# A layer stack's gating stage: running gate sums read back from memory as rows, z units issued back to back, and the gating product summed by quarters

### What does this kernel compute?

```python
h = x * (1.0 + sc1) + sh1                     # adaLN; the context tokens likewise
proj = h @ w_in[l]                            # q, k, v, z, gating columns ab, ...
ab = proj[..., OFF_AB:OFF_HY].reshape(b, n, 2, 2, DN_HEADS)
g = -jnp.exp(a_log) * jax.nn.softplus(ab[..., 0, :] + dt_bias)
beta = jax.nn.sigmoid(ab[..., 1, :])
...
g = lax.cumsum(chunks(g), axis=3)             # running sum in chunks of 64 tokens
decay = jnp.exp(jnp.where(tril, g[..., :, None] - g[..., None, :], -jnp.inf))
m = jnp.where(strict, jnp.einsum('bhncd,bhnmd->bhncm', kb, k) * decay, 0.0)
attn = jnp.einsum('bhncd,bhnmd->bhncm', q, k) * decay
...
o = rms_norm(o_dn, norm_w) * jax.nn.silu(z)
```

### What was edited?

The gating product is issued in four parts of four channel tiles, each as soon as its quarter of hT is modulated, two of them inside the adaLN loop; its weights are loaded right behind hT. The running sums gcum (tokens on partitions) are transposed on TensorE, copied to SBUF, written to memory, and read back with each row broadcast over 64 partitions (grow, two buffers). VectorE subtracts gcum from those rows in one operation for each tile. The products gx and the sums L594 are gone. One z unit is projected ahead of the transposes and the other eleven behind them; ScalarE evacuates two z units before each tile's exponentials and the last four after them.

```diff
@@ memory and arena
+        decay_scr = dram("decay_scr", 4, 2, HD, CH)
...
-        gx = area(G0 + 2048, HD, CH)
+        gcT = area(G0 + 512, TOK)
+        grow = [area(at, HD, CH) for at in (G0 + 2048, R0 + 28672)]
@@ sync
             sp.dma_start(hT, a["xcT"]).then_inc(sem("x_in"), 16)
+            sp.dma_start(w_ab, a["w_ab"]).then_inc(sem("wab_in"), 16)
...
-            sp.dma_start(w_ab, a["w_ab"]).then_inc(sem("wab_in"), 16)
@@ tensor
+            def gating_columns(i):
+
+                pe.wait_ge(sem("h_done"), 8 * i + 8)
+                if i == 0:
+                    pe.wait_ge(sem("wab_in"), 16)
+                for k in range(4 * i, 4 * i + 4):
+                    m = mm(bank[5][0:CH, :], w_ab[:, k, :], hT[:, k, :], start=(k == 0), stop=(k == KT - 1))
+                return m
+
...
+                if i > 1:
+                    gating_columns(i - 2)
                 ada_turn(i - 1)
...
             ada_turn(3)
+            gating_columns(2)
+            gating_columns(3).then_inc(sem("abT_ready"), 1)
...
-            pe.wait_ge(sem("wab_in"), 16)
-            pe.wait_ge(sem("h_done"), 32)
-            for k in range(KT):
-                m = mm(bank[0][0:CH, :], w_ab[:, k, :], hT[:, k, :], start=(k == 0), stop=(k == KT - 1))
-            m.then_inc(sem("abT_ready"), 1)
...
+            z_project(1, 0, 1)
+            pe.wait_ge(sem("gating_step"), 8)
             for t in range(4):
-                pe.wait_ge(sem("gx_done"), t + 1)
-                if t == 0:
-                    pe.wait_ge(sem("gating_step"), 7)
-                else:
-                    pe.wait_ge(sem("xm_done"), 4 * t)
-                for b in range(4):
-                    m = mm(bank[4 + b][:, :], const("blockones"), gx.rearrange("p h i -> p (h i)")[:, b * N1:(b + 1) * N1],
-                           start=True, stop=True)
-                m.then_inc(sem("gb_ready"), 1)
-                if t < 3:
-                    z_project(t + 1)
+                m = nc.tensor.transpose(bank[5][0:HD, t * P:(t + 1) * P], gcum[:, t, :], const("ident"))
+            m.then_inc(sem("gating_mm"), 1)
+            z_project(1, 1, 4)
+            z_project(2)
+            z_project(3)
@@ scalar
-            z_evac(0)
+            z_evac(0, 4)
...
             for t in range(4):
+                z_evac(4 + 2 * t, 6 + 2 * t)
                 lat = t < 2
                 act.wait_ge(sem("xmask_done"), t + 1)
...
-                if t < 3:
-                    z_evac(t + 1)
+            z_evac(12, 16)
@@ vector
+            dve.wait_ge(sem("gating_mm"), 5)
+            v.tensor_copy(gcT[0:HD, :], bank[5][0:HD, :]).then_inc(sem("decay_turned"), 1)
...
-                if t:
-                    dve.wait_ge(sem("gb_ready"), t)
-                for d, tri in ((0, "tri_f"), (1, "tri_b")):
-                    m = tt(gx[:, d * H:(d + 1) * H, :],
-                           g_tok[:, t, d * H:(d + 1) * H].unsqueeze(2).broadcast_to([P, H, CH]),
-                           const(tri).unsqueeze(1).broadcast_to([P, H, CH]), ALU.mult)
-                m.then_inc(sem("gx_done"), 1)
-                dve.wait_ge(sem("gb_ready"), t + 1)
+                dve.wait_ge(sem(f"decay_in{t % 2}"), 32 * (t // 2) + 32)
                 if t:
                     dve.wait_ge(sem("exp_done"), t)
-                for b in range(4):
-                    m = tt(xm[:, 8 * b:8 * b + 8, :], bank[4 + b][:, :].rearrange("p (h i) -> p h i", h=8),
-                           gcum[:, t, 8 * b:8 * b + 8].unsqueeze(2).broadcast_to([P, 8, CH]), ALU.subtract)
-                    m.then_inc(sem("xm_done"), 1)
-                dve.wait_ge(sem("xm_done"), 4 * t + 4)
+                tt(xm, grow[t % 2], gcum[:, t, :].unsqueeze(2).broadcast_to([P, HD, CH]), ALU.subtract).then_inc(sem("xm_done"), 1)
+                dve.wait_ge(sem("xm_done"), t + 1)
@@ gpsimd, behind the beta stores
+            pool.wait_ge(sem("decay_turned"), 1)
+            pool.dma_start(decay_scr.rearrange("t u h i -> h (t u) i"), gcT[0:HD, :].rearrange("p (c i) -> p c i", i=CH)
+                           ).then_inc(sem("decay_out"), 16)
+            pool.wait_ge(sem("decay_out"), 16)
+            for t in range(4):
+                if t >= 2:
+                    pool.wait_ge(sem("xm_done"), t - 1)
+                for u in range(2):
+                    pool.dma_start(grow[t % 2][HF[u]], decay_scr[t, u].partition_broadcast(CH)).then_inc(sem(f"decay_in{t % 2}"), 16)
```

More of the change, by code:

```diff
@@ L546, in wide, with z_project @@
                 return m
-            def z_project(i):
-                for s in range(4):
+            def z_project(i, lo=0, hi=4):
+                for s in range(lo, hi):
                     pe.wait_ge(sem(f"slot_in{s}"), i * 16 + 16)
@@ L920, in _, with z_evac @@
             af(gate_row[:, 0, :], gate_row[:, 0, :], ACT.Exp).then_inc(sem("sp_act"), 1)
[L921 to L924, removed]
+            def z_evac(lo, hi):
+                for c in range(lo, hi):
+                    act.wait_ge(sem("zg_proj"), 4 + c + 1)
+                    af(zsT[:, c, :], bank[0 if c % 2 else 3][:, 0:SEQ], ACT.Silu).then_inc(sem("zg_evac"), 1)
             act.wait_ge(sem("rows_in"), 64)
@@ L1206, in _ @@
             dve.wait_ge(sem("abT_ready"), 1)
-            v.tensor_copy(abT[0:CH, :], bank[0][0:CH, :]).then_inc(sem("abT_copied"), 1)
+            v.tensor_copy(abT[0:CH, :], bank[5][0:CH, :]).then_inc(sem("abT_copied"), 1)
             dve.wait_ge(sem("gating_mm"), 1)
```

### What did one profiled run look like?

One profiled execution on the slowest core, in us unless ns is written; L12 is line 12 of the kernel. 1 busy time (PEld: TensorE's weight loads), 2 busy tenths in 40 slices (PEclk: granted clock), 3 DMA queues, 4 the chain that ended last, 5 costly groups with the idle time before them and its releaser, 6 DMA issues.

```text
span 3561.1 us, 31602 instructions
## 1 busy us (share of the span) xinstructions
PE 2900.0 (81%) x10567; PEld 1803.5 (51%) x10567; DVE 2199.4 (62%) x3317; ACT 385.8 (11%) x936; POOL 992.9 (28%) x752
## 2 busy tenths in 40 slices
PE   5899999999999999898999988855555555565555
PEld 1585555556888888445678835722222222222222
DVE  1235766777899212676730023887877878887875
ACT  0122222222100000002310001100000000000000
POOL 0000111111000000102200000566657666766653
PEclk7899999999999999999999999977777777777778
DMA  9335666666544443103334674999999999999997
GB/s 409 151 130 192 220 228 234 227 235 244 211 173 165 159 154 129 45 20 131 101 121 152 235 295 163 421 421 422 421 421 417 421 418 414 422 414 422 416 421 295
DMA packets 147890, 951.85 MB, mean 267 GB/s; under 512 B 35423, under 2 KB 35712, under 8 KB 38484
## 3 DMA queue, kind: packets, MB, share of 16 engines
q0 software_dynamic: 92384, 652.43, 45.4%
q1 hardware_dynamic: 55416, 298.30, 23.2%
HBM read 923.29 MB, written 27.36 MB: 267 GB/s over the span
## 4 chain that ended last, share of the span: by engine, by line
PE 55%; DMA 23%; DVE 11%; issue 6%; POOL 5%; ACT 0%; SPq 0%; DVEq 0%; POOLq 0%; ACTq 0%
PE bank L545 25%; PE bank L606 16%; DMA arena<-peer_v_in,arena 13%; DMA arena<-peer_u_in,arena 5%; POOL arena L1868 5%; PE bank L891 3%; DMA arena<-w_ada_in 3%; DVE arena L1704 2%; PE bank L854 2%; DMA arena<-w_out_in 2%; PE bank L802 1%; DVE arena L1539 1%; DVE arena L1725 1%; PE bank L749 1%; PE bank L742 1%
## 5 line engine op out<-in xcount | busy, mean ns | idle before, releaser
L891 PE MATMUL bank<-arena 128*128 128x512 f32 x992 | 714.4, 887 | 498.5 <-DMA arena<-peer_v_in,arena 498.5
L545 PE MATMUL bank<-arena 128*128 128x256 f32 x4608 | 1012.7, 382 | 8.5 <-issue 4.7
L545 PEld LDWEIGHTS bank<-arena 128*128 128x128 f32 x4608 | 878.5, 191 | 131.1 <-issue 6.8
L891 PEld LDWEIGHTS bank<-arena 128*128 128x128 f32 x992 | 275.4, 291 | 936.9 <-issue 936.9
L1704 DVE CUSTOM_DVE_ANT_0 arena<-arena 128x2048 f32<-128x2048 f32 x256 | 587.0, 2293 | 234.3 <-DMA arena<-peer_u_in,arena 211.5
L1868 POOL DMA_INDIRECT arena<-peer_u_in,arena x256 | 388.7, 1518 | 758.5 <-issue 534.9
L606 PE MATMUL bank<-arena 128*128 128x512 f32 (+1 forms) x1536 | 556.3, 522 | 0.0
L1868 POOL DMA_INDIRECT arena<-peer_v_in,arena x256 | 453.4, 1771 | 142.2 <-issue 74.3
L606 PEld LDWEIGHTS bank<-arena 128*128 128x128 f32 x1536 | 290.7, 190 | 258.8 <-issue 241.8
L1725 DVE SCALAR_TENSOR_TENSOR arena<-arena 128x2048 f32<-128x2048 f32 x130 | 305.7, 2351 | 41.8 <-DMA arena<-peer_v_in,arena 36.4
L1299 DVE CUSTOM_DVE_ANT_0 arena<-arena 128x2048 f32<-128x2048 f32 x64 | 146.6, 2290 | 137.1 <-DMA arena<-w_ada_in 137.1
(11 more groups left out here) (258 smaller groups left out, 2209.7 us busy)
## 6 DMA issues: line engine op xcount, KB each, us to landing
arena<-w_in_in SPq DMA_DIRECT2D x144, 1024.0 KB, 4.9
arena<-w_ada_in POOLq DMA_DIRECT2D x64, 1024.0 KB, 5.2
arena<-w_ada_in SPq DMA_DIRECT2D x16, 2048.0 KB, 17.2
arena<-w_branch_in SPq DMA_DIRECT2D x32, 1024.0 KB, 4.9
arena<-w_out_in SPq DMA_DIRECT2D x16, 2048.0 KB, 7.9
rec_scr<-arena POOLq DMA_DIRECT2D x16, 1024.0 KB, 4.5
arena<-rec_scr POOLq DMA_DIRECT2D x16, 1024.0 KB, 7.3
arena<-w_q_in SPq DMA_DIRECT2D x16, 1024.0 KB, 9.3
```

The source lines that it names most:

```text
L545: m = mm(bank[b][:, 0:SEQ], wring[:, slot, k, :], src[:, k, 0:SEQ], start=(k == 0), stop=(k == KT - 1))
L891: m = mm(bank[4 * t + j][:, :], diag[:, d % 8, :], ring[buffer[n]][:, j * N1:(j + 1) * N1], start=(d == 0 or d == last_pe[0] + 1), stop=(d ...
```

### How fast was the old version?

| what | value |
|---|---|
| median of 3 runs | 3562.02 us |
| the profiled execution's own time | 3562.67 us |
| its span | 3561.1 us |
| TensorE matmul busy | 2900.0 us, 81% of the span |
| VectorE busy | 2199.4 us, 62% |
| ScalarE busy | 385.8 us, 11% |
| chain that ended last | PE 55%, DMA 23%, DVE 11% |
| granted TensorE clock, 100 to 120 us | 0.58 |
| granted TensorE clock, 160 to 180 us | 0.83 |

### Faster or slower?

The edit saved 0.63% of the run time.

The changed kernel takes 3541.25 us (median of 4 runs, 3539.53 to 3543.45) where the kernel before takes 3563.05 us: ratio 0.9937, 95% interval 0.9926 to 0.9949, so 22 us less. The profiled execution took 3539.53 us, its span is 3537.9 us.

What follows compares the result with a forecast made beforehand. The prediction took TensorE to set the pace in the kernel's front, with everything behind chained to it: 3562 - 18 (running sums, net of new waits) - 4 (gating columns) = 3540 us, range 3532 to 3549.

Steps and rivals of the forecast that it cites:

- the z stage: Z projection up to the heads: sums leave TensorE, a z unit fills its gap, new waits subtracted; net gain 18 us.
- the gating columns: Gating product ahead of z, summed by quarters: 5 of 16.18 us saved, less about 1 for earlier weight load; gain 4 us.
- TensorE gain nearly 21 us: Z stage: 16.5 us of sums and a 5.3 us gap go, about 1.2 us of transposes come back.
- the new waits: Z stage: sums go by transpose, copy, store and broadcast read, then VectorE and ScalarE; z should stall about 3 us.
- The late start: Z stage: first broadcast rows arrive about 10 us after the transpose, which should stall z by about 3 us.
- strongest way to lose: Z stage: rows some 30 us late, ScalarE evacuates behind exponentials, TensorE stands for two z banks; 3570 us; slower 0.04.
- the rounds: Z stage, first two tiles: VectorE and ScalarE need some 14 us each, nearly keeping pace with two z units at 13.8 us.

### Why was the prediction right?

The prediction was 3540 us, 18 us from the z stage (from the start of the z projection, 16 units of one weight tile each, to the first head's projection) and 4 us from the gating columns. Measured were 3541.25 us, 21.8 us less than the kernel before; the profiles give 15.8 us for the z stage and about 5.2 us for the columns. Direction and mechanism held. That the sum of 22 us came out so close is in part luck: the z stage was put 2.2 us too high, and the columns, by these profiles, 1.2 us too low.

**The main cause: TensorE no longer does the running sums nor stands for them, in a stage that TensorE bounds.** From the start of z to the first head's projection the time fell from 135.27 to 119.47 us, and with the running sums through memory alone, the gating product left in one piece, it was 119.53 us (whole kernel 3549.25 us against 3564.58 us). It adds up row by row: the sums' 6.23 + 3 x 3.43 = 16.52 us and the 5.67 us gap ahead of the first are gone, 22.19 us; back come 0.45 us of transposes, a wait of 3.30 us, 1.93 us in the z units behind that wait and 0.71 us for the last evacuation, which leaves 15.80 us. In the forecast's terms: it had TensorE gain nearly 21 us and gains 22.19 - 0.45 = 21.74 us (the gap was put at 5.3 us; the transposes at 1.2 us, for which it names no row, and they took 0.45 us), and it charged 3 us for the new waits, which cost 3.30 + 1.93 + 0.71 = 5.94 us.

**That it was both the gap and the sums.** Keeping the sums on TensorE but with one z unit ahead of the first took 126.81 us for the stage, 8.46 us less: the gap of 5.67 us, and 2.80 us because the first sum then ran in 3.43 us. The other 7.3 us came only with the sums themselves off TensorE: four times 3.43 us, less the 6.39 us that come back.

**The late start was foreseen, its price not in full.** The prediction said that the first broadcast rows come some 10 us after the transposes and that z then stalls by about 3 us. They landed 12.2 us after the transposes ended at 160.09 us (copy 0.69, store 3.79, read 6.57 us, the rest issue), and TensorE stood for 3.30 us. What the forecast did not charge is what follows: the eight z units behind the wait took 57.19 us, and two of the uninterrupted groups of four take 2 x 27.63 = 55.26 us. The granted clock shows why, in windows of the changed kernel (each line: window, its length, busy us and instructions of TensorE's matmuls, its weight loads, VectorE, ScalarE and GpSimd; the last three figures of a line are granted clock, share of the DMA engines, GB/s):

```profile
160.00:180.00 20.00, 20.00 (x95) 17.60 (x94) 6.69 (x6) 3.36 (x5) 3.70 (x7) 1.00 0.86 227
180.00:184.00 4.00, 0.80 (x4) 0.37 (x2) 1.71 (x2) 3.97 (x6) 0.00 (x0) 1.00 1.05 283
184.00:188.00 4.00, 3.90 (x10) 3.18 (x11) 3.97 (x3) 1.51 (x2) 0.85 (x2) 0.57 1.02 260
188.00:200.00 12.00, 12.00 (x57) 10.56 (x56) 7.97 (x7) 5.69 (x7) 0.17 (x1) 1.00 0.78 236
```

TensorE was busy 0.80 us of the four from 180 us; in the next four it worked at 0.57, for the most part at the lower of its two levels (1.2 of 2.4 GHz), and from 188 us at 1.00. Ten matmuls fit into those 3.90 us, where full rate (32 in a unit of 6.91 us) gives 18; the eight that are missing are some 1.7 us by this estimate, most of the 1.93 us. With ScalarE evacuating one more z unit ahead of the exponentials the wait and the slow units both went, and the stage took 114.24 us, 5.23 us less. So the wait was ScalarE's order: the evacuation that TensorE needed stood behind exponentials that were themselves waiting for the first rows. That is the mechanism that the forecast named as its strongest way to lose, with rows some 30 us late and 3570 us; they came 12.2 us after the transposes. The Trainium skill, "TensorE: Matmul & The Clock Gate", section "What's actually happening", has the throttled clock as the default, which activity releases; this trace agrees, with 0.57 behind the wait and 1.00 once the units ran on.

**That the rounds keep pace.** The prediction put a round of VectorE and ScalarE for the first two tiles at some 14 us against two z units at 13.8 us. It measured 12.2 us (subtractions L1250 at 172.38 and 184.57 us): the table load of 1.28 us that the forecast added to it, begun at 182.28 us, ran beside VectorE's products, begun at 182.29 us. With the evacuation moved forward eleven units ran without a wait.

**The last evacuation was left out.** ScalarE's last z evacuation (0.39 us, 0.71 us with the issue around it) used to run while TensorE did the last sum; now the heads wait for it, and the forecast has no term for that.

**The gating columns gave about 5.2 us where 4 were forecast, and not all of it is shown to be theirs.** With the product in quarters alone the kernel took 3557.8 us, 6.4 us less, interval 2.9 to 9.6 us. Three profiles with quarters start z at 123.72 us on average, three with one piece at 128.95 us. In these means 2.8 us are less product on the path (3.58 + 9.73, 3.58 + 9.14 and 4.41 + 10.04 us against 16.18, 16.24 and 16.50 us). Some 2.9 us are the last modulation, which the product no longer waits for: in one piece it started 3.12 us behind the last turn, in quarters 0.00, 0.11 and 0.68 us. The two turns together are 1.2 us shorter. Against that, the last adaLN tile lands 1.5 us later; the forecast allowed 1 us, for the gating weights that now load ahead of it. No run moved that load alone, so it is the likely cause and not a shown one: its 512 KB at the 421 GB/s of that stretch are 1.2 us by estimate. Without the turns that is about 4 us, as forecast.

**A reading that fell.** The traces of before and after alone give the quarters 8.0 us, of which 2.7 us are shorter turns (1.89 + 2.51 us), as if the quarter ahead of them had raised the clock. The turns of the kernel before:

```profile
101.74 3.52 PE bank L525 x16
...
105.67 3.56 PE bank L525 x16
```

But two more kernels with the product in one piece (the running sums through memory alone, and the sums kept on TensorE with one z unit ahead) had turns of 1.89 and 3.05 us, and of 1.89 and 2.79 us. From 102 to 104 us the granted clock was 1.00 in both, and 0.50 in the profile of before. The short first turn comes without the quarters too, so it is the clock's state in one execution. Whether the quarter shortens the second turn (3.10, 2.51 and 1.94 us with quarters) stays open.

### What carries over to other kernels?

Price work that leaves the limiting engine with the gap in front of it and the clock behind it: the sums alone would have been four times 3.43 us, and the gap added 5.67 us and made the first one 2.80 us dearer. When a result takes a longer way round through memory, look at who evacuates the limiting engine's buffers: if that engine waits in program order for the late data, the lateness reaches the limiting engine, and moving one evacuation ahead of that wait was worth 5.2 us. Take a difference of a few microseconds in a stage where TensorE waits for transfers from several profiles, since one pair gave 8.0 us for what is about 5.2 us in three against three.

### What did the runs show of the hardware?

- TensorE's clock in the adaLN stage, where it waits for transfers, is not the same from one execution to the next: the same turn of 16 small matmuls took 1.89 us in two kernels (granted clock 1.00 from 102 to 104 us) and 3.52 us in a third (0.50) with the same code up to there, and the start of z scattered by 2.9 us with it. Behind that, from z to the heads, kernels with the same code repeated within 0.1 us (135.27 and 135.22, 119.47 and 119.53 us), though each has a wait in it.
- A wait of 3.30 us cost 1.93 us more in the eight z units behind it. The other kernel that had it, with the running sums through memory alone, shows nearly the same: 3.48 us of wait, and 57.08 us for the eight units, 1.82 us above 55.26 us.
- ScalarE's change of function cost the table load and nothing else that shows: the last exponential ended at 182.26 us, the load ran from 182.28 to 183.56 us and the next activation started at 183.57 us. The Trainium skill, "ScalarE: Activation LUTs", section "What ACT_TABLE_LOAD costs", gives 1283 ns for the load, which agrees, and 1380 ns of drain on top, which this trace does not show; the measurement decides.
